# Compressed-branch scores of the prompt with block-diagonal keys, and column halves in turn in key compression's second layer

### What is the reference?

```python
def compress_blocks(rows, pe, w1, w2):      # rows (B, T, 4 groups, 64)
    ...
    return jnp.einsum("bngh,hd->bngd", jax.nn.silu(pre), w2)      # 256 hidden -> 64

kc = rms_norm(compress_blocks(full_c[:, :, 0], cmp_pe[0], cmp_w1[0], cmp_w2[0]), qk_gain[1])
vc = compress_blocks(full_c[:, :, 1], cmp_pe[1], cmp_w1[1], cmp_w2[1])
...
lc = (jnp.einsum("bqgrd,bngd->bqgrn", qg, kc).astype(f32) * scale      # 16 heads, 31 blocks in the prompt
      - slopes[None, None, :, :, None] * dist_c[None, :, None, None, :].astype(f32))
pc = masked_softmax(lc, (dist_c >= 0)[None, :, None, None, :])
```

### What was edited?

The scores of the prompt's compressed keys use a tile `kc_apart` in which head `a` = 0 has its keys in partitions 0 to 63 and columns 0 to 30, head `a` = 1 in partitions 64 to 127 and columns 31 to 61, with zeros elsewhere. One product with all 128 partitions of the queries gives both heads. `key_scale` for the prompt clears that tile and writes its two blocks instead of scaling in place. `cmp_scores` has one loop of 8 products, with one semaphore step at its end, in place of two loops of 8 with a wait between them. In `second` the loops are exchanged: the two column halves of the array take turns within each half of the hidden features for the keys, and the four column quarters for the prompt's values.

```diff
+        kc_apart = arena[:, 52900 - 2 * 2 * NCP:52900].rearrange("p (g a n) -> p g a n", g=2, a=2)
...
-                for a in range(2):
-                    r = slice(a * HD, (a + 1) * HD)
-                    for ht in range(2):
+                both = [slice(a * HD, (a + 1) * HD) for a in range(2)]
+                for ht in range(2):
+                    for a, r in enumerate(both):
                         last = pe.matmul(ps[r, 6, :], w2[:, 0, ht], hid[ht][:, a, 0:4 * NPAGE], start=ht == 0,
                                          stop=ht == 1)
-                    if with_prompt(u):
-                        for ht in range(2):
+                if with_prompt(u):
+                    for ht in range(2):
+                        for a, r in enumerate(both):
                             last = pe.matmul(ps[r, 7, 0:2 * PCH], w2[:, 0, ht],
                                              hid[ht][:, a, 4 * NPAGE:], start=ht == 0, stop=ht == 1)
...
-                    for q in range(4):
-                        for gp in range(2):
-                            for ht in range(2):
+                    for gp in range(2):
+                        for ht in range(2):
+                            for q in range(4):
                                 last = pe.matmul(ps[32 * q:32 * q + NCP, 6, gp * HD:(gp + 1) * HD],
...
                 if i < PAIRS:
                     ...
+                    do(dve.scalar_tensor_tensor(k2, k2, gain, by, ALU.mult, ALU.mult), hs_out)
                 else:
-                    k2, by = kcP.rearrange("p g n -> p (g n)"), ps[:, 6, 0:2 * NCP]
-                do(dve.scalar_tensor_tensor(k2, k2, gain, by, ALU.mult, ALU.mult), hs_out)
+                    by = ps[:, 6, 0:2 * NCP].rearrange("p (g n) -> p g n", g=2)
+                    do(dve.memset(kc_apart, 0.0))
+                    for a in range(2):
+                        r = slice(a * HD, (a + 1) * HD)
+                        do(dve.scalar_tensor_tensor(kc_apart[r, :, a], kcP[r], gain[r], by[r], ALU.mult, ALU.mult),
+                           hs_out if a else None)
...
-            for a in range(2):
-                if a == 1:
-                    pe.wait_ge(pc_mm, 2 * i + 1)
-                for kt in range(KT):
-                    hh = 2 * kt + a
-                    h0 = a * HD
-                    last = pe.matmul(ps[:, cmp_bank(i), hh * NCP:(hh + 1) * NCP], qT[h0:h0 + HD, kt, i * P:(i + 1) * P],
-                                     kcP[h0:h0 + HD, kt // 4], start=True, stop=True)
-                last.then_inc(pc_mm, 1)
+            for kt in range(KT):
+                last = pe.matmul(ps[:, cmp_bank(i), 2 * kt * NCP:(2 * kt + 2) * NCP], qT[:, kt, i * P:(i + 1) * P],
+                                 kc_apart[:, kt // 4].rearrange("p a n -> p (a n)"), start=True, stop=True)
+            last.then_inc(pc_mm, 1)
...
-                dve.wait_ge(pc_mm, 2 * i + 2)
+                dve.wait_ge(pc_mm, i + 1)
```

### What did one profiled run look like?

One profiled execution on the slowest core, in us unless ns is written; L12 is line 12 of the kernel. 1 busy time (PEld: TensorE's weight loads), 2 busy tenths in 40 slices (PEclk: granted clock), 3 DMA queues, 4 the chain that ended last, 5 costly groups with the idle time before them and its releaser, 6 DMA issues.

```text
span 2228.1 us, 34563 instructions
## 1 busy us (share of the span) xinstructions
PE 2102.3 (94%) x11718; PEld 1652.1 (74%) x11718; DVE 1429.2 (64%) x2213; ACT 557.9 (25%) x1302; POOL 1040.7 (47%) x985
## 2 busy tenths in 40 slices
PE   8999999998897779999999999999999999999998
PEld 6867777877675467778878878888556778888787
DVE  5568788665885247655674278876898466556732
ACT  2102102014685212212110032242662022212000
POOL 3331000002211656798944245554793568888432
PEclk9999999997899899999999999999999999999999
DMA  4235333303112971712121312222341212122221
GB/s 181 94 96 183 118 120 95 117 30 114 64 40 97 343 265 57 264 76 76 76 85 72 128 47 93 77 76 82 115 170 59 114 60 92 76 92 86 79 79 65
DMA packets 87742, 236.86 MB, mean 106 GB/s; under 512 B 11441, under 2 KB 60722, under 8 KB 73234
## 3 DMA queue, kind: packets, MB, share of 16 engines
q1 hardware_dynamic: 66722, 192.19, 24.3%
q0 software_dynamic: 7024, 29.90, 4.0%
q10 hardware_dynamic: 13824, 12.59, 1.8%
HBM read 218.17 MB, written 23.73 MB: 109 GB/s over the span
## 4 chain that ended last, share of the span: by engine, by line
PE 66%; DVE 19%; issue 5%; SPq 3%; ACT 3%; DMA 2%; POOL 1%; ACTq 0%; POOLq 0%; DVEq 0%
PE ps L465 31%; PE ps L596 19%; PE ps L1293 6%; DVE sbuf L625 2%; DMA sbuf<-w_gu 1%; SPq L2132 1%; PE ps L1809 1%; DVE sbuf L2963 1%; DVE sbuf L2662 1%; PE ps L1206 1%; SPq L1133 1%; PE ps L1822 1%; PE ps L1697 1%; PE ps L3307 1%; DVE sbuf L2671 1%
## 5 line engine op out<-in xcount | busy, mean ns | idle before, releaser
L465 PE MATMUL ps<-sbuf 128*128 128x272 f32 x3452 | 807.3, 395 | 21.2 <-DMA sbuf<-w_nsa_in 8.1
L465 PEld LDWEIGHTS ps<-sbuf 128*128 128x128 f32 x3452 | 657.3, 191 | 168.4 <-issue 14.9
L596 PE MATMUL ps<-sbuf 128*128 128x272 f32 x2288 | 530.5, 393 | 10.1 <-POOL sbuf L619 3.6
L619 POOL TENSOR_TENSOR sbuf<-sbuf 128x256 f32<-128x256 f32 (+1 forms) x462 | 466.3, 1009 | 107.8 <-PE ps L596 63.2
L596 PEld LDWEIGHTS ps<-sbuf 128*128 128x128 f32 x2288 | 432.8, 190 | 107.2 <-issue 4.9
L1293 PE MATMUL ps<-sbuf 128*128 128x256 f32 (+1 forms) x1280 | 298.2, 392 | 6.1 <-ACT sbuf L1371 4.5
L1293 PEld LDWEIGHTS ps<-sbuf 128*128 128x128 f32 x1280 | 243.9, 192 | 58.3 <-issue 6.2
L523 POOL TENSOR_TENSOR sbuf<-sbuf 128x512 f32<-128x512 f32 (+2 forms) x46 | 82.9, 1802 | 329.0 <-PE ps L465 139.6
L492 ACT ACTIVATE sbuf<-ps 128x272 f32<-128x272 f32 x92 | 36.5, 397 | 610.6 <-PE ps L465 546.9
L635 ACT ACTIVATE sbuf<-ps 128x272 f32<-128x272 f32 x198 | 78.6, 397 | 408.3 <-PE ps L596 288.9
L2050 POOL MEMSET sbuf<- 128x512 f32 x1 | 0.5, 527 | 241.8 <-DVE sbuf L1502 241.8
(11 more groups left out here) (400 smaller groups left out, 2636.5 us busy)
## 6 DMA issues: line engine op xcount, KB each, us to landing
sbuf<-w_gu SPq DMA_DIRECT2D x44, 1024.0 KB, 5.8
sbuf<-w_down SPq DMA_DIRECT2D x32, 704.0 KB, 5.5
sbuf<-cmp_pages SPq DMA_DIRECT2D x160, 128.0 KB, 2.5
sbuf<-w_ssd_in SPq DMA_DIRECT2D x20, 1024.0 KB, 4.8
sbuf<-cmp_pages ACTq DMA_DIRECT2D x96, 128.0 KB, 3.3
sbuf<-w_nsa_in SPq DMA_DIRECT2D x9, 1024.0 KB, 4.8
sbuf<-sel_v SPq DMA_DIRECT2D x64, 128.0 KB, 4.3
sbuf<-sel_k SPq DMA_DIRECT2D x64, 128.0 KB, 3.8
```

The source lines that it names most:

```text
L465: last = pe.matmul(ps[:, bank_of(u, j), 0:HALF], a[:, kt * P:(kt + 1) * P], b[:, kt], start=kt == 0, stop=kt == kts - 1)
L596: last = pe.matmul(ps[:, bank, 0:HALF], weights[:, kt * P:(kt + 1) * P], moving[:, kt], start=k == 0 and kt == 0, stop=kt == KQ - 1, skip_ ...
L619: do(pool.tensor_tensor(one_or_both([place[name] for name in of]), one_or_both(x), one_or_both(y), ops[BLOCK_SUMS[of[0]][1]]), f_sums)
```

### What were the times without the change?

| | before |
|---|---|
| median of three runs | 2231.5 us |
| profiled execution, its own time | 2230.2 us |
| its span | 2228.1 us |
| mean granted TensorE clock | 0.974 |
| TensorE matmuls busy | 2102.3 us (94%) |
| VectorE busy | 1429.2 us (64%) |
| ScalarE busy | 557.9 us (25%) |
| GpSimd busy | 1040.7 us (47%) |
| chain that ended last: TensorE, VectorE | 66%, 19% of the span |

### What was predicted before the run?

The prediction took TensorE as the limit where the change acts: 8.2 + 0.5 + 1.2 + 1.0 = 10.9 us less, 2 us absorbed, so about 9 us off 2231.5, giving 2222.5 us, range 2216 to 2229.

### Faster or slower?

Change in run time: -0.53%.

The changed kernel takes 2218.6 us (median of six runs, 2212.2 to 2221.8) where the kernel before takes 2228.7 us (median of six, 2219.0 to 2237.2). The ratio is 0.9947, with a 95% interval of 0.9927 to 0.9968: 0.3 to 0.7% faster, at best guess 12 us (the two medians lie 10 us apart). The profiled execution took 2212.6 us, at a mean granted clock of 0.979 against 0.974 before; it is one of the fastest of the six, and the 17 us between the two profiled spans are more than the interval allows for the change.

A forecast was written before the change was run, and what follows sets the result against it.

The forecast's parts named there:

- The price of a product: Compressed scores: a record costs 118 to 129 ns, not by streaming its 31 moving columns; 64 replace 128.
- 8.2 us for the products: Compressed scores: halving 128 records to 64 takes away 8.2 to 8.9 us; the sum uses 8.2.
- 0.5 for the stop between the two halves: Compressed scores: the stop goes, part of the 1.4 us idle before L1697, saving 0.5 us.
- Alternating column halves can overlap only if neighbouring records go to different parts: Second layer: neighbouring records must go to different array parts to overlap; 1.2 us from values, 1 us from keys.
- term of 1 us from the keys in all four units: Second layer, keys: alternating column halves saves 1 us, at most 4 x 0.8 = 3 us.
- the 240 ns that the forecast read as the cost of one: Second layer, keys: eight records of 512 columns take 1.94 us, some 240 ns each, four times over.
- The keys' gain at the end of the kernel: Second layer, keys: 1 us counted in the sum, with TensorE taken as the limit where the change acts.
- The values: Second layer, the prompt's values (L1213): alternating column quarters saves 1.2 us of 2.4 us.
- VectorE's added work: Before the scores: one memset of 124 columns and one more small scaling, 0.3 us, probably hidden.
- 2 us absorbed in the attention stage: Attention stage: VectorE and ScalarE, close behind TensorE, absorb 2 us of the 10.9 us saved.
- The strongest counter-case: Around L1822 and L1842: shorter bursts lower the granted clock, 15 us lost against 9 won, 2238 us; slower 0.08.
- the term with the wrong mechanism: Second layer, keys: 1 us saved because alternating column halves overlap only when neighbouring records go to different parts.

### Why was the prediction right, and where its steps missed?

**Main cause.** The kernel became faster (ratio 0.9947) because TensorE, which sets the pace there, issues half as many products for the compressed scores: from the first score to the next product the four tiles take 7.3 us in place of 16.1, 8.8 us less. "At equal clock" means that the common slope of the runs, 1.6 us for 0.001 of mean granted clock, is taken out; the 95% margin stands in parentheses. The block-diagonal scores alone gave 8.7 us (1.9) at equal clock, a ratio of 0.9934; giving each head its own full-row product again took 9.5 us (2.4) back; issuing the eight products three times over cost 16.4 us (2.0).

**The price of a product: right in kind, a little too high.** The forecast said that the products do not cost by their 31 columns, and put 118 to 129 ns on a record whatever it holds. Measured: one record every 112 ns with 64 rows and 31 columns, with 128 rows and 31 columns, and with 128 rows and 62 columns. The Trainium skill, TensorE: Matmul & The Clock Gate, section "LDWEIGHTS (loading the stationary operand)", says that a weight load costs by its columns and not by its rows. The trace agrees: 188 ns for the median load of 64 rows by 128 columns, 192 ns for 128 by 128. The forecast's 8.2 us for the products and 0.5 for the stop between the two halves make 8.7 us, measured 8.8, but that is two errors that cancel. With 32 full-row records a tile and no stop the four tiles took 14.75 us: 1.4 us less than the 16.1 before, and 7.5 us more than the changed kernel's 7.3. So the halved products gave 7.5 us and not 8.2, and the missing stop gave 1.0 to 1.4 us (0.25 us in each of the two tiles at full clock) and not 0.5. The forecast took the stop from the 1.4 us of idle time before the scores, of which 1.1 us are a wait for VectorE that stayed.

**"Alternating column halves can overlap only if neighbouring records go to different parts": wrong.** This is the step that failed, with its term of 1 us from the keys in all four units. The halves ran side by side before the change too: eight records of 512 columns took 1.94 us before and after, while four records of one half take 1.93 us, so the 240 ns that the forecast read as the cost of one were half of 430. It took 1.94 us for each of the four units, which makes 7.8 us, where the group's busy time was 9.5: three units had nothing to give. Only blocks of eight records kept the next block back; its first record started with their fifth. There were such blocks in the one key unit with prompt columns (3.87 us, now 2.10) and in the prompt's values (2.05 us from first to last record, now 0.77). With blocks of four in place of alternation both were as fast, 2.15 and 0.79 us.

**The keys' gain at the end of the kernel: none.** The forecast took TensorE as the limit wherever the change acts; in the last key unit VectorE was. The 1.8 us went into a wait: the bias product behind waited 2.4 us for VectorE before, 4.3 us after. The new order alone, with a ratio of 1.0002 (0.9984 to 1.0020), gave 1.7 us (1.4) at equal clock. The values got 1.3 us shorter in the trace, where the forecast had 1.2.

**VectorE's added work: not hidden.** The forecast had 0.3 us, probably hidden, and left it out of its sum. The memset takes 0.16 us and the two scalings 0.28 us each in place of one, and TensorE's wait for them grew from 1.0 to 1.6 us.

**2 us absorbed in the attention stage: about half of it shows, and the clock gave more back.** The forecast let VectorE and ScalarE, close behind TensorE, take back 2 us. TensorE's waits for VectorE and ScalarE in that stage grew by 1.2 us (14.7 to 15.9), 1.0 us of it before the products of L1822 and L1837, which wait for ScalarE. But the stage became 12.3 us shorter, from 188.9 to 176.6 us, with only 6.3 us of scores and 1.3 us of values taken out of it. Its granted clock was 0.95 in place of 0.91, so the lower level (1.2 GHz) held for some 17 us in place of 34. The strongest counter-case, that shorter bursts would lower the clock, came out with the other sign: it was behind the long bursts that the clock fell. In the kernel before it was at the lower level from the end of each of the four tiles' scores on, for 20.5 us in all; in the changed kernel behind none, and the whole execution has 96 us at that level in place of 117. In the three profiled kernels with 16 products of 31 columns a tile it fell at the end of all twelve bursts, and in the four with eight products of 62 columns at the end of none of sixteen. With 24 products of 62 columns, the longest bursts of all, it fell inside one of four and at the end of none, so it is not the longest bursts that come before most of the falls. Over all runs with a recorded clock, 12 of the changed kernel have 0.9768 on average and 40 of the kernel before 0.9750, a difference of 0.0018 (0.0015); at 1.6 us per 0.001 that is about 3 us, between 0.4 and 5. Giving each head its own full-row product again took the mean to 0.9739, 0.0029 (0.0018) below the changed kernel. That the clock goes with the form of the scores is shown. How much of it every run gains is open: 20.5 us at half clock would be 0.0046 of the mean, more than the averages differ by.

**The sum.** Scores 8.8, values 1.3, less 0.6 for VectorE: 9.5 us on the path, against 9 forecast; measured at equal clock 11.2 us (1.9), and 10.1 us by the first medians. The forecast 2222.5 us against 2218.6 us is off by 3.9 us, within the scatter of single runs; 2.8 us of that are the median of the kernel before, which was 2231.5 us over three runs and 2228.7 over six. That it came so close is in part luck: the term with the wrong mechanism was small, the overrated keys and the 2 us of absorption cancelled, the two terms of the scores were off in opposite ways, and the forecast had no gain by the clock.

### What carries over to other kernels?

Where a line's busy time over its count is far above what its moving columns need, count weight tiles, not columns: a zero-padded block-diagonal tile that halves the number of products about halves the time, as here with 62 columns in place of 31. Before reordering products over column parts of the array, look whether they already run side by side: compare the time of n records in one part with that of 2n in two, and keep blocks of one part at four records, the length that worked here; eight did not. Read also where the clock falls: here it fell behind each burst of the scores and no longer did with half as many products, which the busy times alone do not tell. A saving of TensorE counts only where TensorE is what the next step waits for; 1.8 us in front of a wait for VectorE were worth nothing.

### What did the runs show of the hardware?

- Products of different column parts of the array run side by side, also where the program gives one part's block first and then the next one's, if the blocks are short: with eight records in a column quarter the next quarter started with the fifth (530.957 and 530.963 us), with four all four quarters together took 0.79 us from first to last record. The Trainium skill, TensorEngine Tiling (Array Packing), section "Key Properties", says that different tiles can load weights and multiply in parallel, and the runs agree: 32 records of column quarters took 0.77 us from first to last in place of 2.05.
- Products of one row half can start ahead of earlier ones of the other. In the kernel before, all scores of a tile come ahead of L1809 in the program, and the timeline has:

```profile
545.16 3.66 PE L1697 MATMUL ps<-sbuf 64*128 64x31 f32 x29
548.56 0.37 PE L1809 MATMUL ps<-sbuf 64*128 64x128 f32 x1
548.66 0.27 PE L1697 MATMUL ps<-sbuf 64*128 64x31 f32 x1
548.77 0.27 PE L1809 MATMUL ps<-sbuf 64*128 64x128 f32 x1
548.77 0.27 PE L1697 MATMUL ps<-sbuf 64*128 64x31 f32 x1
548.88 0.27 PE L1809 MATMUL ps<-sbuf 64*128 64x128 f32 x1
548.89 0.27 PE L1697 MATMUL ps<-sbuf 64*128 64x31 f32 x1
```

- The Trainium skill, TensorE: Matmul & The Clock Gate, section "The mechanism", says that matmuls start and end strictly in program order. The rows above differ, by three scores that start after L1809 has begun, and the measurement decides.
- The time of a run follows its mean granted clock closely, 1.6 us for 0.001, and the clock of one and the same kernel ranged from 0.970 to 0.981. A difference of 10 us needs that number beside it.
- The clock fell to the lower level (1.2 GHz) at the end of each burst of 16 score products of 31 columns (twelve bursts of twelve, in three kernels) and at the end of none of 8 products of 62 columns (none of sixteen, in four kernels). In the low stretches behind the first kernel's bursts TensorE was busy all the time (20.5 us of 20.5), so the busy share alone does not show them.
